# Hybrid encoder layer: six raw output-weight buffers, early splits, and pooling evictions on two engines

**Profiler page.** How to read it: one execution, slowest core, us unless ns; L and a number is a source line. 1 busy time by engine, 2 the same in 40 slices (tenths; PEclk the granted TensorE clock), 3 DMA queues, 4 the chain that set the end, 5 groups by cost and what they waited for, 6 DMA issues and landing times.

```text
span 3233.5 us, 43695 instructions
## 1 busy us (share of the span) xinstructions
PE 3092.4 (96%) x15912; PEld 2610.5 (81%) x15912; DVE 1815.1 (56%) x1875; ACT 1429.4 (44%) x1770; POOL 475.2 (15%) x391
## 2 busy tenths in 40 slices
PE   7998999999985999999999999999999999999995
PEld 6997888878874888888888888888888888888874
DVE  6545777765655545545555455544545445455478
ACT  3215777771112444444444444444444444444453
POOL 2544241311112000000000000010000000000025
PEclk9999999999986999999999999999999999999998
DMA  6331010113334565665656656566565656656575
GB/s 208 123 108 50 11 31 25 40 41 117 117 128 155 183 218 182 208 210 189 211 182 210 206 193 208 182 210 201 199 208 182 217 185 207 208 184 216 186 256 197
DMA packets 371530, 532.70 MB, mean 165 GB/s; under 512 B 36720, under 2 KB 311920, under 8 KB 371440
## 3 DMA queue, kind: packets, MB, share of 16 engines
q1 hardware_dynamic: 356560, 488.50, 44.8%
q0 software_dynamic: 10656, 38.80, 4.7%
q10 hardware_dynamic: 4224, 4.19, 0.4%
HBM read 470.62 MB, written 60.82 MB: 164 GB/s over the span
## 4 chain that ended last, share of the span: by engine, by line
PE 84%; issue 5%; DVE 3%; POOL 2%; POOLq 2%; DMA 2%; ACT 1%; DVEq 1%; SPq 0%; ACTq 0%
PE ps_gu L864 43%; PE ps_y L901 20%; PE ps_o L772 6%; PE ps_pv L708 4%; PE ps_t L697 3%; PE ps_s L662 2%; PE ps_x L878 2%; PE ps_s L663 2%; PE ps_l L789 1%; PE ps_x L843 1%; POOLq L1554 1%; POOLq L1562 1%; POOL qkv L1568 1%; PE ps_m L717 1%; DMA out_y<-ln_more 1%
## 5 line engine op out<-in xcount | busy, mean ns | idle before, releaser
L1407 DVE TENSOR_TENSOR w_l<-w_raw,w_h 128x2048 fp32r<-128x2048 f32 x380 | 879.5, 2314 | 776.9 <-ACT w_h L1128 776.9
L1128 ACT ACTIVATE w_h<-w_raw 128x2048 fp32r<-128x2048 f32 x384 | 734.5, 1913 | 610.7 <-PE ps_gu L864 387.8
L864 PE MATMUL ps_gu<-w_h,x_h 128*128 128x512 f32 x2048 | 810.0, 395 | 3.8 <-DVE hf L1487 2.3
L864 PE MATMUL ps_gu<-w_h,x_l 128*128 128x512 f32 x2048 | 800.1, 391 | 0.0
L864 PE MATMUL ps_gu<-w_l,x_h 128*128 128x512 f32 x2048 | 799.2, 390 | 0.0
L864 PEld LDWEIGHTS ps_gu<-w_h,x_l 128*128 128x128 f32 x2048 | 385.4, 188 | 82.0
L864 PEld LDWEIGHTS ps_gu<-w_h,x_h 128*128 128x128 f32 x2048 | 385.7, 188 | 81.3 <-DVE hf L1487 2.8
L864 PEld LDWEIGHTS ps_gu<-w_l,x_h 128*128 128x128 f32 x2048 | 386.1, 189 | 77.4
L901 PE MATMUL ps_y<-w_h,hh 128*128 128x512 f32 x1024 | 322.9, 396 | 0.0
L901 PE MATMUL ps_y<-w_l,hh 128*128 128x512 f32 x1024 | 316.6, 390 | 0.0
L901 PE MATMUL ps_y<-w_h,hl 128*128 128x512 f32 x1024 | 315.8, 390 | 0.0
(11 more groups left out here) (215 smaller groups left out, 4030.4 us busy)
## 6 DMA issues: line engine op xcount, KB each, us to landing
w_raw<-in_w_gate SPq DMA_DIRECT2D x256, 512.0 KB, 3.6
w_raw<-in_w_up SPq DMA_DIRECT2D x256, 512.0 KB, 4.6
w_raw<-in_w_down SPq DMA_DIRECT2D x128, 1024.0 KB, 4.9
xin<-in_x SPq DMA_DIRECT2D x16, 512.0 KB, 5.7
xln_d<-xln SPq DMA_DIRECT2D x16, 512.0 KB, 5.2
res<-xln_d SPq DMA_DIRECT2D x16, 512.0 KB, 3.2
h_d<-hid SPq DMA_DIRECT2D x16, 512.0 KB, 2.6
acc_d<-acc SPq DMA_DIRECT2D x16, 512.0 KB, 2.6
```

Source lines behind the costliest of these rows:

```text
L864: last = nc.tensor.matmul(out_gu, a[:, k, tok], w[:, kk, :], start=k == 0 and q == 0, stop=k == KD - 1 and q == 2)
L1128: nc.scalar.activation(w_h[:, c % RING, :], w_raw[:, c % RING, :], ACT.Copy).then_inc(w_hi, 1)
L1407: nc.vector.tensor_tensor(w_l[:, c % RING, :], w_raw[:, c % RING, :], w_h[:, c % RING, :].bitcast(f32), ALU.subtract).then_inc(w_lo, 1)
```

**Starting point.**

| what | before |
|---|---|
| median of 3 runs | 3232.23 us (3231.7 to 3238.14) |
| the profiled execution's own time | 3235.32 us |
| its span | 3233.5 us |
| PE, DVE, ACT, POOL busy share of the span | 96%, 56%, 44%, 15% |
| L1079, copy to `wo_h` on ACT | x8, median 1056 ns |
| L1085, pooling eviction on ACT | x8, 1105 ns mean |
| L1343 and L1345, first `mix_lo` on DVE | 0.69 and 0.68 us, from 729.65 us on |
| chain that ended last, DMA `early<-in_w_out` | 4.63 us from 714.98, 5.05 us from 721.97 |
| last window result on POOL (L1624) | starts at 657.5 us |

**Task.**

```python
def token_mixer(x, ...):                      # 1024 tokens, twice; D_MODEL = 1024
    proj = x @ w_in
    q, k, v, u = ...                          # 8 query heads, 2 key/value heads, 512 pooling columns
    attn = block_attention(q, k, v)           # softmax attention, 128-token blocks
    pool = pool_mixer(u, w_pool, pool_scale)  # 4 windows; (window mean - u) @ w_pool[g], times pool_scale
    return jnp.concatenate([attn, pool], axis=-1) @ w_out

def trunk(x, ...):
    x = layer_norm(x, ln_in_g, ln_in_b)
    mix = token_mixer(x, ...)
    x = layer_norm(ALPHA * x + mix, ln1_g, ln1_b)
    ff = expert_choice_ffn(x, w_router, w_gate, w_up, w_down)   # 16 experts, D_FF 2048
    return layer_norm(ALPHA * x + ff, ln2_g, ln2_b)
```

**Modification.** There are six slots for raw output-weight tiles: three as before and three in the pooling buffers `upad`, `win_a`, `win_b`, which are loaded once the last window result is written. ScalarE copies tiles 0 to 2, and VectorE subtracts tiles 0 and 1, at step 32 of the last attention slot. The even pooling tiles are evicted by ScalarE, the odd ones by VectorE. The remaining copies and subtractions, and the first token tile's split, stand between the evictions. The constants of the next stage are loaded once the last value product is done.

```diff
+        WO_SLOTS = W_RING + 3
+        WO_EARLY = 3
+        wo_slot = [wo_raw[:, i, :] for i in range(W_RING)] + [a[:, 0:D] for a in (upad, win_a, win_b)]
...
             for k in range(KM):
-                if k >= W_RING:
-                    sp.wait_ge(wo_lo, k - W_RING + 1)
-                sp.dma_start(wo_raw[:, k % W_RING, :], w_out[k * P:(k + 1) * P, :]).then_inc(wo_in[k % W_RING], 16)
+                if k == W_RING:
+                    sp.wait_ge(m_ready, GROUPS * NW)
+                if k >= WO_SLOTS:
+                    sp.wait_ge(wo_lo, k - WO_SLOTS + 1)
+                sp.dma_start(wo_slot[k % WO_SLOTS], w_out[k * P:(k + 1) * P, :]).then_inc(wo_in[k % WO_SLOTS], 16)
+            sp.wait_ge(pv_done, NQB * SLOTS)
...
                 if n >= 2:
-                    pe.wait_ge(pl_ready, n - 1)
+                    pe.wait_ge((pl_act, pl_dve)[n % 2], n // 2)
...
+                    if last_s and t == NSTEP:
+                        for k in range(WO_EARLY):
+                            wo_hi_copy(k)
...
-            for n in range(GROUPS * NW):
+            act.wait_ge(b_const, 80)
+            wo_after = {0: (3,), 2: (4, 5), 4: (6, 7)}
+            for n in range(0, GROUPS * NW, 2):
                 g, w = divmod(n, NW)
+                if g == 1 and w == 2:
+                    act.wait_ge(pl_dve, NW // 2)
+                    act.drain()
+                    mix_hi(0, 0, True)
                 act.wait_ge(pm_done, n + 1)
-                act.wait_ge(b_const, 80)
                 nc.scalar.activation(mix_pl[:, w, g * SEQ:(g + 1) * SEQ], ps_s[n % 2][:, :], ACT.Identity,
-                                     scale=psc[:, w:w + 1]).then_inc(pl_ready, 1)
-                if n < KM:
-                    wo_hi_copy(n)
-            for k in range(GROUPS * NW, KM):
-                wo_hi_copy(k)
-            act.drain()
-            mix_hi(0, 0, True)
+                                     scale=psc[:, w:w + 1]).then_inc(pl_act, 1)
+                for k in wo_after.get(n, ()):
+                    wo_hi_copy(k)
             stage_end(act, 2)
...
+                    if last_s and t == NSTEP:
+                        for k in range(WO_EARLY - 1):
+                            wo_lo_sub(k)
...
-            for k in range(KM):
-                dve.wait_ge(wo_hi, k + 1)
-                nc.vector.tensor_tensor(wo_l[:, k, :], wo_raw[:, k % W_RING, :], wo_h[:, k, :].bitcast(f32),
-                                        ALU.subtract).then_inc(wo_lo, 1)
+            def pool_scale_up(n):
+                g, w = divmod(n, NW)
+                dve.wait_ge(pm_done, n + 1)
+                nc.vector.tensor_scalar(mix_pl[:, w, g * SEQ:(g + 1) * SEQ], ps_s[n % 2][:, :], psc[:, w:w + 1], None,
+                                        ALU.mult).then_inc(pl_dve, 1)
+
+            dve.wait_ge(b_const, 80)
+            pool_scale_up(1)
+            wo_lo_sub(2)
+            wo_lo_sub(3)
+            pool_scale_up(3)
+            wo_lo_sub(4)
+            pool_scale_up(5)
+            for k in range(5, KM):
+                wo_lo_sub(k)
             mix_lo(0, 0)
+            pool_scale_up(7)
             stage_end(dve, 2)
```

More of the change, by code:

```diff
@@ L191, in encoder_layer @@
         c_const = sem("c_const")
-        wo_in = [sem(f"wo_in{i}") for i in range(W_RING)]
+        WO_SLOTS = W_RING + 3
+        WO_EARLY = 3
+        wo_slot = [wo_raw[:, i, :] for i in range(W_RING)] + [a[:, 0:D] for a in (upad, win_a, win_b)]
+        wo_in = [sem(f"wo_in{i}") for i in range(WO_SLOTS)]
         wo_hi, wo_lo = sem("wo_hi"), sem("wo_lo")
@@ L311, in encoder_layer @@
         kt_full, kt_free = sem("kt_full"), sem("kt_free")
-        u_in, m_ready, pm_done, pl_ready = sem("u_in"), sem("m_ready"), sem("pm_done"), sem("pl_ready")
+        u_in, m_ready, pm_done = sem("u_in"), sem("m_ready"), sem("pm_done")
+        pl_act, pl_dve = sem("pl_act"), sem("pl_dve")
         def stage_end(eng, n):
@@ L1019, in exp, with wo_hi_copy @@
                                      accum_out=rsum[:, i:i + 1]).then_inc(exp_ready, 1)
+            def wo_hi_copy(k):
+                act.wait_ge(wo_in[k % WO_SLOTS], 16 * (k // WO_SLOTS + 1))
+                nc.scalar.activation(wo_h[:, k, :], wo_slot[k % WO_SLOTS], ACT.Copy).then_inc(wo_hi, 1)
             k_hi_copy()
@@ L1074, in mix_hi @@
                 nc.scalar.activation(mx_h[:, sl, NW:KM, :], mix_pl[:, :, cols], ACT.Copy).then_inc(mx_hi, 1)
-            def wo_hi_copy(k):
-                act.wait_ge(wo_in[k % W_RING], 16 * (k // W_RING + 1))
-                nc.scalar.activation(wo_h[:, k, :], wo_raw[:, k % W_RING, :], ACT.Copy).then_inc(wo_hi, 1)
-            for n in range(GROUPS * NW):
+            act.wait_ge(b_const, 80)
+            wo_after = {0: (3,), 2: (4, 5), 4: (6, 7)}
+            for n in range(0, GROUPS * NW, 2):
                 g, w = divmod(n, NW)
+                if g == 1 and w == 2:
+                    act.wait_ge(pl_dve, NW // 2)
+                    act.drain()
+                    mix_hi(0, 0, True)
                 act.wait_ge(pm_done, n + 1)
-                act.wait_ge(b_const, 80)
                 nc.scalar.activation(mix_pl[:, w, g * SEQ:(g + 1) * SEQ], ps_s[n % 2][:, :], ACT.Identity,
-                                     scale=psc[:, w:w + 1]).then_inc(pl_ready, 1)
-                if n < KM:
-                    wo_hi_copy(n)
-            for k in range(GROUPS * NW, KM):
-                wo_hi_copy(k)
-            act.drain()
-            mix_hi(0, 0, True)
+                                     scale=psc[:, w:w + 1]).then_inc(pl_act, 1)
+                for k in wo_after.get(n, ()):
+                    wo_hi_copy(k)
             stage_end(act, 2)
@@ L1303, in row_max, with wo_lo_sub @@
                                      negate=True).then_inc(max_ready, 1)
+            def wo_lo_sub(k):
+                dve.wait_ge(wo_hi, k + 1)
+                nc.vector.tensor_tensor(wo_l[:, k, :], wo_slot[k % WO_SLOTS], wo_h[:, k, :].bitcast(f32),
+                                        ALU.subtract).then_inc(wo_lo, 1)
             k_lo_sub()
```

**Outcome.** The edit hardly moved the run time (-0.19%).

The changed kernel takes 3228.05 us (median of 22 runs, 3226.74 to 3231.87). The kernel before, run 22 times beside it, takes 3235.51 us (3231.36 to 3238.74). The ratio is 0.9981 with a 95% interval of 0.9974 to 0.9987: faster by 0.19%, which on 3235.5 us is 6.1 us (4.2 to 8.4). The two medians alone differ by 7.46 us, which lies in the same interval. The profiled executions have spans of 3225.4 us after and 3233.5 us before.

The account below looks back on a forecast made before the run. The prediction took the wait for the split of the raw output weights to hold up the projection, with VectorE setting the end after the change. Sum: 3232.2 - 4.8 + 0.3 = 3227.7 us, range 3224.0 to 3231.5.

Parts of the forecast that it names:

- that half of its account: Ahead of the output projection: ScalarE doing all pooling evictions beside all copies stands, with the loads, behind TensorE's 7.25 us wait.
- the waits for loads vanish and attention is not delayed: Attention's end: six of eight weight tiles load early; two gaps of about 5 us vanish, attention delayed 0.1 us at most.
- VectorE sets the end: Pooling to projection: VectorE's 13.6 us of work plus 0.75 us waiting ends near 725.8 us, saving 4.8 us.
- the clock: Projection's start: clock falls again, first 5 us at half speed; slower recovery loses up to 1.5 us, holding gains 2.6 us.
- 0.3 us of loss: Term added to the forecast sum beside the 4.8 us saved ahead of the output projection: 0.3 us.

Follow-up runs that it names:

- run 22: Not a label but part of "run 22 times": the unchanged kernel before, timed 22 times beside the changed kernel, 3235.51 us (3231.36 to 3238.74).

**Why the prediction was right, and where its steps were off.**

The forecast was 3227.7 us, within 0.2% of before; measured were 3228.05 us and 0.19% less. The closeness of the time is partly luck: it was built on 3232.23 us for the kernel before, the median of three runs, while 22 runs gave 3235.51 us. The forecast saving was 4.5 us, the measured one 6.1 us (4.2 to 8.4). Whether the change is worth more or less than 0.2% can't be told: the interval runs from 0.13% to 0.26%.

**The main cause.** The time between the pooling and the output projection became shorter: from the first pooling matmul to the first projection matmul 23.27 us before, 17.79 us after, 5.48 us less. Before, the raw weights came through three buffers, in a ring of copy, subtraction, load and copy that began only after attention; ScalarE did all copies and evictions, and the first token tile was split at the very end. Two of these loads, 4.63 and 5.05 us, stood on the chain that ended last; after the change none does. The change put six buffers in place of three, did three copies and two subtractions while attention still ran, gave four of the eight evictions to VectorE, and put the first token tile's split ahead of the last evictions. The table has the kernel before with one of these parts added, and the changed kernel with one of them taken out (one profile each):

| kernel | gap | TensorE idle before projection | first 96 projection records |
|---|---|---|---|
| before | 23.27 us | 7.25 us | 24.62 us |
| before, with six buffers alone | 20.57 us | 5.68 us | 24.66 us |
| before, with the early splits alone | 19.68 us | 3.81 us | 23.39 us |
| changed, three buffers | 19.39 us | 3.73 us | 24.88 us |
| changed, no early splits | 18.90 us | 3.79 us | 23.55 us |
| changed | 17.79 us | 3.79 us | 23.71 us |
| changed, with 26 transposes on TensorE in the gap | 17.79 us | 0.95 us | 22.07 us |
| changed, ScalarE evicts all | 16.59 us | 2.17 us | 22.06 us |

The six buffers alone give 2.70 us, the early splits alone 3.59 us; taken out of the changed kernel they cost only 1.60 and 1.11 us, for there VectorE's row of work would end late anyway and hides part of them. The shared evictions take 1.20 us away: with ScalarE evicting all tiles the gap was 16.59 us. The prediction had named ScalarE's evictions, beside the loads, as what stood behind TensorE's wait; that half of its account doesn't hold, since they are no longer in the way once the loads are there and three copies are done early. Splitting the first token tile ahead of the last evictions is the fourth part. It was not run alone, and its worth isn't shown. With the split last, 2.66 us stood behind the last eviction; with it ahead, and ScalarE evicting all, 0.09 us. But its high part then took 1.05 us of ScalarE's full row ahead of the last evictions (723.33 to 724.38 us), so an estimate from these rows is 1.5 us off the gap in that kernel. In the changed kernel the low part (723.45 to 724.66 us) lies on VectorE's full row, where it would take as long behind the last eviction.

**Right: the waits for loads vanish and attention is not delayed.** The three early copies were to fit 3.11 us of idle time of ScalarE and to delay attention by 0.1 us at most. They took 2.96 us together, and ScalarE still waited 0.27 us for the value product. Attention did end 0.48 us later in this profile, but not by the loads or the copies: the value product at 486.96 us began 0.02 us later than before, the one at 504.24 us already 0.48 us later, and the first load of output weights is issued at 623 us. The six other kernels lost 0.2 to 0.5 us in the same stretch of 17 us; why stays open.

**Right: VectorE sets the end.** Four evictions, six subtractions and the low part of the first token tile were to end at 725.8 us and the projection to start at 726.2 us. VectorE ended at 725.94 us and the projection started at 726.04 us. In terms of the gap that is 17.79 us against 18.43 us forecast, and three sizes were off. An eviction takes 1.28 us instead of 1.22. Operations start 0.08 to 0.09 us sooner than the one before ends, so the seven from tile 5 on took 7.09 us and not 7.5. From VectorE's end to the projection's first matmul it took 0.10 us and not 0.4. The saving of this step was 5.5 us instead of 4.8.

**Missed: the clock.** It was to fall in the gap, so that the first 5 us of the projection ran at half speed as before, with 0.3 us of loss added to the sum. It fell only about 1.2 us after the projection had started and was full again 3.4 us later. The first 96 projection records took 23.71 us instead of 24.62: 0.9 us gained in this profile where 0.3 us of loss was put in. With 26 transposes that kept TensorE busy through the gap, the clock never fell there and they took 22.07 us. How much of the 0.9 us a typical execution gains is open: the changed kernel with three buffers idled as long (3.73 us) and took 24.88 us for these records, no less than the kernel before. The Trainium skill, page "TensorE: Matmul & The Clock Gate", section "What's actually happening", says that the number of matmuls at the lower clock varies between runs of the same kernel. The traces agree as far as kernels with equal idle time go: with 3.73 to 3.81 us of idling, in four kernels, the 96 records took 23.39 to 24.88 us.

**Not seen: the clock at the start of the experts.** The profile after has 2.76 us less on the first 72 gate/up records (16.62 us against 19.38), far from the change. Before, the granted clock rose only in the row 1019 to 1020 us, 6 us after these matmuls began at 1013.90 us; after, it had risen ahead of them, in the row 1007 to 1008 us, and they began at 1008.33 us. The two rows, before and after:

```profile
1019.00:1020.00 1.00, 1.00 (x4) 0.77 (x4) 0.00 (x0) 0.00 (x0) 0.00 (x0) 0.57 0.23 94
...
1007.00:1008.00 1.00, 0.00 (x0) 0.00 (x0) 0.84 (x2) 0.55 (x1) 0.28 (x2) 0.94 0.00 0
```

In the six other kernels the same records took 16.62 to 18.71 us, in no order with the gap. The two profiled spans differ by 8.1 us, and the terms are: 5.48 from the gap, 0.91 from the projection's start, 2.76 from the experts' start, less 0.48 for attention that ended later and less 0.6 in small differences that were not followed up. Whether the change helps the experts' start on average isn't settled; the interval of the measured saving holds the 6.4 us of the gap and the projection's start without it.

**What to carry to other kernels.**

Where several buffers, early work and a better order all shorten the same serial chain, their gains overlap: look for the engine whose row of work is full from the last input to the barrier, and count only what comes off that row. Sharing work between two engines helps only until the second one ends last; here, with the loads no longer waited for, four evictions moved to VectorE cost 1.20 us. Small work ahead of a barrier that needs only early inputs belongs ahead of the last large operations, if the engine that does it there is not the one that ends last; what this was worth here wasn't measured alone. TensorE's idle time at a barrier is paid for again if the clock falls through it: 3.79 us of idling cost 1.64 us more behind the barrier. In the kernel's whole time, 1.6 us was too little to be seen.

**What the runs showed of the hardware that was not expected.**

The granted clock didn't fall at a fixed time after TensorE stopped: before, it fell in the row 726 to 727 us, some 2.5 us after the last pooling matmul ended (723.8 us); in the changed kernel it fell in the row 727 to 728 us, some 5 us after that end (722.25 us), when TensorE was already working again. In the four other kernels in which it fell around the projection's start, the rows give 3.0 to 4.4 us. With 2.17 us of idling (ScalarE evicting all eight tiles), and with 0.95 us (26 transposes in the gap), it didn't fall. A VectorE eviction of 128x1024 float32 from PSUM with a per-partition scale took 1.28 us, on ScalarE 1.11 us.
